# An expert loop over eight token tiles: written out, with two accumulators in turn, the tile's end cut into pieces, and a gather that waits for its own slot

### What is the reference?

```
def block(xb):                                  # 128 tokens
    q = (xb @ wq).reshape(T, PEER_HEADS, PEER_DQ)             # 8 heads
    s1, s2 = scores of q's two halves against 128 keys each
    v1, i1 = top_k(s1, 16); v2, i2 = top_k(s2, 16)
    vs, flat = top_k(all 256 sums v1 + v2, 16)
    e = i1[flat // 16] * 128 + i2[flat % 16]    # 16 experts of a token and head
    gate = softmax(vs)
    a = einsum('td,thkd->thk', xb, u_tab[e])
    return einsum('thk,thkd->td', gate * gelu(a), v_tab[e])
x = x + ga2 * block(h2);  y = rms_norm(x, g_final)
```

### What was edited?

The loop over tiles is written out on all engines, so that waits compare with constants and the last tile has no work for a ninth (on SP: no load of a tile that is not used; on the others: no query, choice, mixer quarters). Two accumulators are used in turn, `acc[i % 2]`; for their room in PSUM `ps_t` now shares `mix`. The finish of tile i-1 (and, for i = 0, of the context tokens) becomes three pieces that DVE does in unit 0 of tile i: `finish_sums` after row pair 1, `finish_squares` after pair 5, `finish_norm` after pair 7, with ACT's root after pair 6. `x1` takes the next `x` in unit 2. The store of y and the loads of `cat` and `next_x` are waited for in another order on SP. POOL waits for each row's own slot.

```
-    TAKE_AFTER = 3
+    SUMS_AT, SQUARES_AT, ROOT_AFTER, NORM_AT, TAKE_AT = (0, 1), (0, 5), 6, (0, 7), (2, 1)
-        acc, ps_q, ps_s = cx["acc"], ...
-        mix, ps_t = psum("mix", [P, 2 * BANK]), psum("ps_t", [P, 2 * BANK])
+        acc, ps_q, ps_s = [psum("acc0", [P, D]), cx["acc"]], ...
+        mix = psum("mix", [P, 2 * BANK])
+        ps_t = mix
 SP:
+                for i in range(NL):
+                    if i + 1 < NL:
+                        sp.wait_ge(turned, i + 1)
+                        sp.wait_ge(copied, i + 1)
+                        sp.dma_start(cat, t["cat"][i + 1]).then_inc(cat_in, 16)
+                    if i == 0:
+                        sp.wait_ge(acc_read, 1)
+                        sp.dma_start(gate2[:], mod_vector(t, 1, 5)).then_inc(gate2_in, 16)
                     sp.wait_ge(y_ready, i + 1)
+                    sp.dma_start(t["y"][i], x1[:]).then_inc(y_out, 16)
+                    if i + 1 < NL:
+                        sp.wait_ge(handed, i + 1)
+                        sp.dma_start(next_x[:], t["x"][i + 2]).then_inc(x_in, 16)
 POOL:
-                with pool.Fori(0, NL) as i:
+                for i in range(NL):
                     for h in range(PH):
+                        pool.wait_ge(chosen, i * PH + h + 1)
                         for k in range(UNIT):
-                            if k % GROUP == 0:
-                                pool.wait_ge(chosen, i * PH + (h + 1))
-                                if h == 0 and k == 6:
-                                    pool.wait_ge(c_y_out, 16)
-                                pool.wait_ge(summed, i * U_T + (h * UNIT + k + GROUP))
+                            row = i * U_T + h * UNIT + k
+                            if row >= RING:
+                                pool.wait_ge(summed, row - RING + 1)
 PE:
-                        if h == 0:
-                            pe.wait_ge(acc_read, i + 1)
+                        if h == 0 and i:
+                            pe.wait_ge(acc_read, i)
 mix_quarter:                   + pe.wait_ge(h2T_ready, n)       - pe.wait_ge(mix_read, n)
 turn:                          + pe.wait_ge(mix_read, n + 1)    - pe.wait_ge(h2T_ready, n)
 DVE:
+                def finish_sums(n):
+                    if n:
+                        dve.wait_ge(summed, n * U_T)
...
+                    sums = acc[(n + 1) % 2]
+                    nc.vector.tensor_tensor(sums[:], sums[:], gate2[:], ALU.mult)
+                    dve.drain()
+                    nc.vector.tensor_tensor(x1[:], x1[:], sums[:], ALU.add)
+                            if (h, g) == SUMS_AT:
+                                finish_sums(i)
+                            if (h, g) == SQUARES_AT:
+                                finish_squares(i)
+                            if (h, g) == NORM_AT:
+                                finish_norm(i)
+                            if (h, g) == TAKE_AT:
+                                dve.wait_ge(y_out, 16 * i + 16)
+                                nc.vector.tensor_copy(x1[:], next_x[:]).then_inc(handed, 1)
```

More of the change, by code:

```diff
@@ L1554, in _, with root_last @@
                 soften(0, 0)
-                act.wait_ge(c_meansq, 1)
-                nc.scalar.activation(st[:, 2:3], st[:, 1:2], ACT.Sqrt).then_inc(c_rooted, 1)
-                with act.Fori(0, NL) as i:
+                def root_last(n):
+                    act.wait_ge(p_meansq, n + 1)
+                    nc.scalar.activation(st[:, 2:3], st[:, 1:2], ACT.Sqrt).then_inc(p_rooted, 1)
+                for i in range(NL):
                     for h in range(PH):
+                        following = h + 1 < PH or i + 1 < NL
                         for g in range(GROUPS):
@@ L1608, in choose_sums @@
                     dve.drain()
-                    if not (isinstance(i, int) and h == 0):
+                    if i or h:
                         dve.wait_ge(softened, i * PH + h)
@@ L1705, in context_end @@
-                    dve.drain()
+                    nc.vector.scalar_tensor_tensor(out=x1[:], in0=x1[:], scalar=st[:, 3:4], in1=gfin,
+                                                   op0=ALU.mult, op1=ALU.mult).then_inc(y_ready, 1)
                 begun = PICKS + cx["v_done"]
-                dve.wait_ge(y_out, 16)
+                dve.wait_ge(iota_ready, 1)
                 context(begun, begun + BESIDE_MIX)
@@ L1744, in _ @@
-                            if h == NEXT_UNIT and g == MODULATE_AFTER:
-                                modulate(i + 1, gain[:], shift[:])
-                    dve.wait_ge(summed, i * U_T + (U_T + RING))
-                    nc.vector.tensor_tensor(acc[:], acc[:], gate2[:], ALU.mult)
-                    dve.drain()
-                    nc.vector.tensor_tensor(x1[:], x1[:], acc[:], ALU.add).then_inc(acc_read, 1)
-                    dve.drain()
-                    nc.vector.tensor_tensor_reduce(out=h2[:], in0=x1[:], in1=x1[:], scale=1.0, scalar=0.0,
-                                                   op0=ALU.mult, op1=ALU.add, accum_out=st[:, 0:1])
@@ new lines, in _ @@
+                            if (h, g) == SQUARES_AT:
[4 more added lines that the diff above has]
+                                dve.wait_ge(y_out, 16 * i + 16)
+                                nc.vector.tensor_copy(x1[:], next_x[:]).then_inc(handed, 1)
+                            if i + 1 < NL and h == NEXT_UNIT:
+                                if g == RESIDUAL_AFTER:
+                                    residual(i + 1, gate1[:])
+                                if g == MODULATE_AFTER:
+                                    modulate(i + 1, gain[:], shift[:])
@@ L1765, in build @@
+                finish_sums(NL)
+                finish_squares(NL)
+                finish_norm(NL)
 def build(nc, t):
@@ L1789, in build @@
             cx = {"ring": rows[:, 4:10], "slots": 6, "spare": [rows[:, r] for r in (0, 1, 2, 3, 10, 11, 12)],
-                 "last": [rows[:, r] for r in (12, 13, 14)], "v_expert": rows[:, 15, 0:P].bitcast(U32),
+                 "g2": rows[:, 12], "v_expert": rows[:, 15, 0:P].bitcast(U32),
                  "wt": rows[:, 15, P:2 * P],
```

156 lines of the change are left out of this document (67 added, 89 removed).

### Where does the old version spend its time?

The page is one execution under the profiler, slowest core; times in us unless marked ns, Lnnn a source line. Parts: engine busy times, 40 slices in busy tenths (PEclk is TensorE's granted clock), DMA queues, the critical chain, the costliest instruction groups (busy, mean ns, idle before and its releaser), DMA issues.

```text
span 3722.4 us, 36909 instructions
## 1 busy us (share of the span) xinstructions
PE 3049.1 (82%) x10144; PEld 1546.1 (42%) x10144; DVE 2558.0 (69%) x6098; ACT 918.7 (25%) x2300; POOL 1443.1 (39%) x1304
## 2 busy tenths in 40 slices
PE   6985996984588889878987888798788878987887
PEld 4753443442244434434443443344334434433443
DVE  3457775784777766766676677667667766776667
ACT  1211111111123222222232223222222322222232
POOL 0004554333444434434443444344344434443443
PEclk8987997996899999999998999999999999999999
DMA  8545776659899999999999999999999999999998
GB/s 350 187 129 215 270 254 236 235 208 355 350 408 402 406 367 406 398 366 404 410 402 370 408 392 402 369 406 406 371 392 408 399 372 405 409 411 364 397 399 338
DMA packets 228147, 1319.09 MB, mean 354 GB/s; under 512 B 24721, under 2 KB 44625, under 8 KB 95313
## 3 DMA queue, kind: packets, MB, share of 16 engines
q0 software_dynamic: 184320, 1208.04, 81.2%
q1 hardware_dynamic: 43600, 108.41, 7.9%
HBM read 1306.34 MB, written 10.01 MB: 354 GB/s over the span
## 4 chain that ended last, share of the span: by engine, by line
DVE 23%; DMA 18%; PE 17%; issue 13%; ACT 3%; DVEq 2%; POOL 1%; ACTq 0%; POOLq 0%
DMA room<-in_uv,expert 16%; PE acc L1510 13%; DVE room L1731 8%; PE mix L1474 3%; DVE wt L1652 2%; DMA room<-in_uv,room 1%; ACT gelu L1562 1%; DVE work L1636 1%; DVE work L1632 1%; DVE picked L1639 1%; DVE ind L1600 1%; DVE ind L1593 1%; ACT diag L1567 1%; POOL room L1437 1%; DVE work L1594 1%
## 5 line engine op out<-in xcount | busy, mean ns | idle before, releaser
L1510 PE MATMUL acc<-room,diag 128*128 128x512 f32 x4096 | 1968.3, 630 | 438.2 <-ACT diag L1567 438.1
L1437 POOL DMA_INDIRECT room<-in_uv,expert x1024 | 1151.1, 1124 | 1601.8 <-PE acc L1510 1382.7
L1731 DVE CUSTOM_DVE_ANT_0 room<-room,h 128x1024 f32<-128x1024 f32 x1024 | 1230.7, 1222 | 414.6 <-DMA room<-in_uv,expert 411.8
L1510 PEld LDWEIGHTS acc<-room,diag 128*128 128x128 f32 x4096 | 787.7, 200 | 1517.3 <-issue 862.8
L1567 ACT ACTIVATE diag<-ident,wt 128x128 f32<-128x128 f32 x1024 | 377.6, 397 | 534.1 <-PE acc L1510 399.9
L1562 ACT ACTIVATE gelu<-dot 128x2 f32<-128x2 f32 x512 | 104.4, 204 | 1217.8 <-DVE dot L1731 1216.3
L1008 PE MATMUL region<-hT_then_w_out,w 128*128 128x512 f32 x800 | 366.4, 619 | 45.5 <-DVE seen L1195 45.0
L996 POOL DMA_INDIRECT room<-in_uv,cexpert x223 | 255.4, 1145 | 241.7 <-DVE acc L1181 121.0
L1652 DVE SCALAR_TENSOR_TENSOR wt<-gelu,rz,ex 128x2 f32<-128x2 f32 x512 | 113.4, 221 | 244.1 <-ACT gelu L1562 237.2
L1451 PEld LDWEIGHTS ps_q<-h2T,wq 128*128 128x128 f32 x2080 | 252.7, 199 | 55.2 <-issue 55.2
L1451 PE MATMUL ps_q<-h2T,wq 128*128 128x128 f32 x2080 | 254.3, 283 | 22.4 <-issue 21.2
(11 more groups left out here) (313 smaller groups left out, 2028.2 us busy)
## 6 DMA issues: line engine op xcount, KB each, us to landing
w<-in_w_in SPq DMA_DIRECT2D x49, 512.0 KB, 4.7
room<-in_w_ada SPq DMA_DIRECT2D x12, 2048.0 KB, 17.4
room<-in_uv,expert POOLq DMA_INDIRECT x1024
room<-in_wq SPq DMA_DIRECT2D x8, 1024.0 KB, 7.2
wq<-in_wq SPq DMA_DIRECT2D x1, 7168.0 KB, 47.1
xt<-in_x SPq DMA_DIRECT2D x9, 512.0 KB, 19.4
next_h<-scratch_cat SPq DMA_DIRECT2D x9, 512.0 KB
next_x<-in_x SPq DMA_DIRECT2D x9, 512.0 KB, 8.2
```

The source lines that it names most:

```text
L1437: nc.gpsimd.indirect_dma_start(out=uv[:, k % RING, :], out_offset=None, in_=t["uv"], in_offset=bass.IndirectOffsetOnAxis(ap=expert[:, h % ...
L1510: last = nc.tensor.matmul(acc[:, a * BANK:(a + 1) * BANK], diag[:, k % DIAG, :], uv[:, k % RING, D + a * BANK:D + (a + 1) * BANK], start=( ...
L1731: last = nc.vector.tensor_tensor_reduce(out=uv[:, k % RING, 0:D], in0=uv[:, k % RING, 0:D], in1=h2[:], scale=1.0, scalar=0.0, op0=ALU.mult ...
```

### How fast was the old version?

| | |
|---|---|
| median of 3 runs | 3737.35 us (3735.28 to 3739.52) |
| the profiled execution | 3724.22 us, span 3722.4 us |
| expert loop in the span | 957.9 us (first copy to `h2`) to the end; 345.4 us from one tile to the next on average (957.9 to 3375.5, seven steps) |
| busy: PE, DVE, ACT, POOL | 82%, 69%, 25%, 39% of the span |
| DMA in the span | 1319 MB, of which 1208 MB by gathers |

### Faster or slower?

Run time went down by 3.8%.

The changed kernel takes 3596.82 us (median of 4 runs, 3591.30 to 3597.29), against 3736.32 for the kernel before (4 runs): a ratio of 0.9619, interval 0.9606 to 0.9632. The forecast was 3613, the range 3575 to 3685. The profiled spans stand 126.9 us apart (3722.4 and 3595.5), where the sum said 124.5.

A forecast was written before the change was run, and what follows sets the result against it. Gathers on the DMA engines were taken as the bound, losing time at tile ends and inside tiles. Gains of 63 + 54 + 4 + 3.5 = 124.5 us off 3737.35 gave 3613 us, range 3575 to 3685.

The forecast's parts named there:

- The tile's end: Between tiles: with wait, finish and branch gone from there, 9.0 us gained at each of seven ends, 63 us.
- The 2.2 us that unit 0 was to lose: In a tile's first unit: the moved finish makes DVE busy, slowing gathers to 399 GB/s, 2.2 us lost per tile.
- The gather's own slot: Inside tiles: each gather pair starts some 1.5 us earlier, closing half of 108.3 us of loss, 54 us.
- Code written out: Loop over tiles: nothing added; the branch's wait, 32.0 us in eight passes, was counted inside the tile ends.
- The tile end's price: Between tiles: nothing is reduced for 15.7 us; 11.2 us lost at each end, 78.6 us in all.
- Start and end: Kernel's start and end: context finish off the first reduction's path, 4 us; fewer loads and shorter last weighing, 3.5 us.
- a mean set by memory: Rival, whole span: a capped mean share of memory traffic slows gathers once pauses fill; no change, 3737 us; chance 0.03.
- Written-out code starved: Rival, all engines: instruction fetching shares full DMA engines and stalls an engine; slower, up to 3860 us; chance 0.05.
- the band (326 to 332): Sign, from one tile's copy to the next: 326 to 332 us says the gaps inside tiles closed by half.

The follow-up runs named there:

- e5: The kernel before with POOL's gather loop alone written out, the pair's wait kept: 3743.97 us, ratio 0.9995.
- e9: The kernel before with PE's expert loop alone written out: 3750.66 us, ratio 1.0002.
- e10: The kernel before with ACT's expert loop alone written out: 3741.85 us, ratio 0.9982.
- e8: The changed kernel with the mixer's residual moved from the sixth unit to the first position it may have: 3603.57 us, ratio 0.9618 to the kernel before.
- e4: The changed kernel with the finish at the tile's end, one accumulator and POOL's wait once per row pair: 3653.08 us, ratio 0.9757 to the kernel before.
- e7: The changed kernel with the finish at the tile's end and one accumulator, own slots kept: 3618.32 us, ratio 0.9655 to the kernel before.
- e3: The kernel before, its loop and finish kept, but POOL waits for each row's own slot: 3685.7 us, ratio 0.9855.
- e1: The changed kernel, but POOL waits once for each two rows again: 3622.12 us, ratio 0.9678 to the kernel before.
- e6: The kernel before with DVE's expert loop alone written out: 3707.78 us, ratio 0.9897.
- e11: The kernel before with the loops of PE, ACT and DVE written out, POOL's and SP's kept: 3699.41 us, ratio 0.9867.
- e2: The changed kernel with the three finishing pieces together at the tile's end: 3618.81 us, ratio 0.9679 to the kernel before.

### Why was the prediction right, point by point?

The total was right to 2.4 us on the profiled spans, and that is luck in part: the loss at the ends fell by 14 us more than the sum had for it, and that between them by 14 less. The median fell 12.6 further, since the profiled run of the kernel before lay 13 us under its timed runs and that of after among its own. Where those 13 us lie can be seen in e5, e9 and e10, which run as the kernel before does: their profiles have 79 to 83 us of loss at the ends, as the earlier trace rows gave (78.6), but 103, 120 and 106 between them, not 92.9.

*The tile's end*, forecast 63: the loss there fell by 77.2. The 2.2 us that unit 0 was to lose each time did not appear. The step that failed is the reading of the earlier trace rows, by which a unit with as busy a DVE as the one at 399 loses as much as that. In the kernel after, unit 0 runs at 419 and the stretch behind unit 5 at 379, with DVE busy for 31.6 of 40 us in both. What `residual` does to the units behind it is another matter: e8 shows that its place moves the loss.

*The gather's own slot*, forecast 54 as half of what could close: the loss between the ends fell by 40.3. The mechanism was right: between e4 and e7, which differ in this alone, PE's end to the gather's start fell from 1.99 to 0.39 us, 1.6, and in the loop (e3) from 2.46 to 0.98, 1.48 (forecast some 1.5). But its size was that of the kernel before. What such a step brings depended on what stood around it: 52 us in the loop, 35 to 38 with the code written out, 22 to 25 with the finish moved as well. Of the 40.3, about 21 are there in e1 and e4 already, which keep the pair's wait (71.6 and 71.9).

*Code written out*, costed at nothing beside the tile's end: this was the wrong term. With its companions in e4 it is worth 85 us, more than the own slots and the moved finish together. DVE's loop is 37 of it, whose pauses the prediction had inside the tile's end, where they stood to be gained anyway; the rest it did not have. The total hides this error. Going from before by e4 (85 us) and own slots with the second accumulator (34) to the moved finish (22), the parts make 141. The moved finish and DVE's loop are 59 of them (forecast 63), the own slots 34 (forecast 54), and what e4 has beyond DVE's loop 48, where the forecast had 7.5 for start and end. One term that was too large paid for one that was missing.

*The tile end's price* is not in proportion to the stall, nor set by it alone. On the mean of seven ends, from the last weighing to the next reduction and in us lost: 16.1 and 11.2 before, 1.1 and 0.2 after. But a stall of 11.5 us cost 8.3 in e6, 7.3 in e11 and 4.6 in e2, and one of 11.9 cost 5.4 in e4. So 3 to 7 us are bridged by the rows in the ring. The gathers on their way at that moment (2.6 in e6, 3.1 in e2) explain a part of this at most, since e4 has 2.2; the rest stays open.

*Start and end*, forecast 7.5: the first copy comes at 949.27, not 957.89, of which some 2.5 us come from the stages ahead. No window at the loop's start is at 199 GB/s now; 950 to 954 has 335. The last weighings wait 0.27 us, not 1.78. With 126.9 - 77.2 - 40.3, 9.4 us are left for both, 6.9 without those of the stages ahead.

*The rivals.* Of a mean set by memory nothing is left: 418 to 420 GB/s at the ends and 409 to 417 over 300 us, one core at work. The Trainium skill, page "DMA: Bandwidth & Descriptors", section "Where 436 GB/s comes from", has some 358 as the limit between memory and SBUF; the trace disagrees with it here. Written-out code starved nobody: fewer instruction packets than before and no unnamed wait on DVE ahead of the copy. The Trainium skill, page "Runtime: NRT & Kernel Launch", section "Instruction fetch mechanics", says that straight code is fetched ahead, mostly hidden, and that a taken branch breaks this; the trace agrees, with a pause of some 4.5 us a pass at DVE's branch. The tile's period is 329.88 us, in the band (326 to 332) that was to say that half the gaps closed.

What stays open: the 52.6 us that the change still loses between the ends. Neither the place of `residual` nor the wait for the list of experts is the cause by itself; e2, with a stall at each end, loses only 32.1 there. The trace of the kernel after gives a lead that no run follows: the slow windows are mostly those in which PE has no pause. In the stretch at 379, the windows 1532 to 1536 and 1544 to 1548 move 299 and 307 GB/s, and PE is busy for all of both. From 980 to 3560, 325 of 645 windows of 4 us have PE busy for 3.9 us or more, and they hold 42.1 of the 52.8 us lost there. So PE's other work (queries, mixer quarters, `turn`) may hold the sums back; that it does is not shown.

### What carries over to other kernels?

Count a loop's back edge by the engine that the others wait for at that place: here DVE's loop alone cost 37 us in eight passes, PE's, ACT's and POOL's nothing measurable while it stood. Measure how long a stall the ring bridges in the kernel at hand before you price one: here it was 3 to 7 us, by kernel. Expect two fixes of one stall to be worth less together than apart. A wait that is certain to be over still makes a gather later (0.5 us here) when it forces a second wait instruction in front of it: put it where it is needed once. When a total comes out right, measure its terms too: here two errors of 14 us cancelled.

### What did the hardware show that was not expected?

- A gather on POOL that follows a separate semaphore instruction starts 0.74 to 0.78 us after that instruction. In one kernel (e4), a gather that had to wait starts 0.79 us after PE's last matmul with such an instruction ahead of it, and 0.27 where it holds the wait itself.
- With all three expert loops of PE, ACT and DVE written out, the gain (0.0133) is not clearly above that of DVE's alone (0.0103; the intervals overlap), and PE's or ACT's alone is within 0.2% of nothing.
- With the pauses filled, gathers of 8 KB rows ran at 409 to 417 GB/s over stretches of 300 us and at 418 to 420 around the tile ends: nothing slowed them as the pauses went.
